# Inverse norms of a streaming attention step: from a row in DRAM to a column spread by TensorE

**Profiler page.** One profiled execution on the slowest core, in us unless ns is written; L12 is line 12 of the kernel. 1 busy time (PEld: TensorE's weight loads), 2 busy tenths in 40 slices (PEclk: granted clock), 3 DMA queues, 4 the chain that ended last, 5 costly groups with the idle time before them and its releaser, 6 DMA issues. The chain is left out here.

```text
span 845.8 us, 13204 instructions; the slowest of 8 cores (822.4 to 845.8 us)
## 1 busy us (share of the span) xinstructions
PE 730.7 (86%) x4882; PEld 686.9 (81%) x4882; DVE 523.0 (62%) x996; ACT 460.6 (54%) x836; POOL 179.0 (21%) x266
## 2 busy tenths in 40 slices
PE   4489977599839599897879999999799999999995
PEld 4469877598839499895458989999799999999995
DVE  3543786468618599857369783448466666644542
ACT  5513444247719567897735556566565555534430
POOL 1264544245404067562000010000100000000000
PEclk9889999789969599998889999999899999999998
DMA  8847669657682656634627230000184555555521
GB/s 258 256 94 80 82 91 97 87 82 93 103 106 65 191 142 185 178 101 137 164 61 233 45 76 1 26 2 1 41 292 148 180 174 174 180 176 176 172 92 53
DMA packets 45743, 103.52 MB, mean 122 GB/s; under 512 B 10624, under 2 KB 25136, under 8 KB 45040
## 3 DMA queue, kind: packets, MB, share of 16 engines
q1 hardware_dynamic: 42832, 94.90, 46.6%
q0 software_dynamic: 2848, 7.79, 3.3%
HBM read 88.13 MB, written 13.42 MB: 120 GB/s over the span
## 5 line engine op out<-in xcount | busy, mean ns | idle before, releaser
L643 PE MATMUL vacc<-vw_hi,vhi 128*128 128x352 f32 (+1 forms) x272 | 92.0, 338 | 10.4 <-DVE vlo L832 10.4
L643 PE MATMUL vacc<-vw_lo,vhi 128*128 128x352 f32 (+1 forms) x272 | 90.9, 334 | 0.0
L643 PE MATMUL vacc<-vw_hi,vlo 128*128 128x352 f32 (+1 forms) x272 | 90.7, 333 | 0.0
L2058 PE MATMUL facc<-fa_hi,fw_hi 128*128 128x272 f32 x256 | 74.4, 291 | 0.0
L2058 PE MATMUL facc<-fU_hi,fw_hi 128*128 128x272 f32 x256 | 74.2, 290 | 0.0
L2058 PE MATMUL facc<-fa_hi,fw_lo 128*128 128x272 f32 x256 | 74.1, 289 | 0.0
L2058 PE MATMUL facc<-fU_hi,fw_lo 128*128 128x272 f32 x256 | 74.1, 289 | 0.0
L2058 PE MATMUL facc<-fU_lo,fw_hi 128*128 128x272 f32 x256 | 73.7, 288 | 0.0
L2058 PE MATMUL facc<-fa_lo,fw_hi 128*128 128x272 f32 x256 | 73.7, 288 | 0.0
L1164 PE MATMUL kacc<-kx_hi,kw_hi 128*128 128x416 f32 x160 | 60.2, 376 | 14.8 <-DVE kw_lo L1222 11.1
L2174 DVE TENSOR_TENSOR fw_lo<-fw_raw,fw_hi 128x1024 fp32r<-128x1024 f32 x42 | 51.4, 1224 | 34.4 <-ACT fw_hi L2130 34.4
(11 more groups left out here) (292 smaller groups left out, 1993.5 us busy)
## 6 DMA issues: line engine op xcount, KB each, us to landing
fw_raw<-w_blocks SPq DMA_DIRECT2D x42, 512.0 KB, 3.9
S_all<-w_blocks SPq DMA_DIRECT2D x30, 512.0 KB, 4.0
vraw<-x_tiles SPq DMA_DIRECT2D x17, 512.0 KB
DTn<-x_groups SPq DMA_DIRECT2D x40, 208.0 KB, 3.3
values<-vz POOLq DMA_DIRECT2D x16, 352.0 KB, 15.6
keys<-late SPq DMA_DIRECT2D x20, 208.0 KB, 2.0
pV<-values SPq DMA_DIRECT2D x4, 1024.0 KB, 14.2
vraw<-w_queries SPq DMA_DIRECT2D x7, 512.0 KB
```

Source lines behind the costliest of these rows:

```text
L643: mm = pe.matmul(acc[u % 3][0:rows, 0:HALF_Z], xs[i % 2][:, c, 0:rows], ws[:, c, cols], start=(c == 0 and j == 0), stop=(c == DC - 1 and j ...
L2058: mm = pe.matmul(acc[u % ACC][:, 0:T], w[s % WR][:, c, :], a, start=first and i == 0, stop=last and i == 2)
```

**Starting point.**

- measured times, us: 861.82 (median), 854.53, 893.18
- profiled execution, span of its slowest core (core 1): 845.8 us
- spans of the eight cores: 822.4 to 845.8 us
- granted TensorE clock, mean of core 1: 0.936
- busy share of the span: PE, DVE, ACT, POOL: 86%, 62%, 54%, 21%
- DMA, mean over the span: 103.52 MB, 122 GB/s

**Task.**

```python
D_MODEL = 1024; SEQ = 2048; N_META = 16; DEC_SEQ = 16   # 2064 prompt rows, and 16 of the core's stream
EPS = 1e-6

def _rmsnorm(x, g):
    x32 = x.astype(jnp.float32)
    y = x32 * lax.rsqrt(jnp.mean(x32 * x32, axis=-1, keepdims=True) + EPS)
    return (y * g.astype(jnp.float32)).astype(x.dtype)

def _project(h, g, w_in, kn_g, kn_b):
    z = _rmsnorm(h, g) @ w_in
    qa, ka, va, qi, ki, wi, qb, kb, vb = jnp.split(z, cuts, axis=-1)
    ki = _layernorm(ki, kn_g, kn_b)
    ...
```

**Change tried.** Each tile is loaded twice: turned, for the products, and as 128 plain rows of 4 KB, into three row buffers. ScalarE squares the plain rows and sums them along the free dimension in the same instruction. GpSimd turns the sum into the factor with two instructions, two tiles ahead. The folds, the one-column matmuls, ScalarE's reading of their sums and the store to DRAM are gone. The factors and the identity matrix stay on the chip over both phases; in the key phase TensorE multiplies each tile's column of factors, broadcast to 128 columns, with a part of the identity (20 small matmuls in all, into a PSUM bank of their own), and ScalarE copies the 416 columns to where the loads put them before.

```diff
             def load_item(i):
                 if i >= SPARE_FROM:
-                    if i - SPARE_FROM < 2:
-                        sp.wait_ge(s_mean, TILES)
+                    sp.wait_ge(s_ss, RT + TILES)
...
-                if FIRST <= i - 2 < FIRST + TILES:
-                    sp.wait_ge(s_square, i - 2 - FIRST + 1)
...
+            def load_tile_rows(n):
+                u = RT + n
+                sp.wait_ge(s_ss, u - ROW + 1)
+                sp.dma_start(x_row[u % ROW][0:rows_of(n), :], x_rows[at(n):at(n) + rows_of(n), :]).then_inc(s_row[u % ROW], 16)
...
             for n in range(TILES):
                 load_item(tile_item(n) + 2)
+                if n + 2 < TILES:
+                    load_tile_rows(n + 2)
...
-            def fold_squares(n):
-                sq = squares[n % 2]
-                pool.wait_ge(s_square, n + 1)
-                for f in range(FOLDS):
-                    half = D_MODEL >> (f + 1)
-                    if f > 0:
-                        pool.wait_ge(s_folded, FOLDS * n + f)
-                    pool.tensor_tensor(sq[:, 0:half], sq[:, 0:half], sq[:, half:2 * half], ALU.add).then_inc(s_folded, 1)
-
-            def inverse_tile(n):
-                rows = rows_of(n)
-                v = rms[0:rows, RT + n:RT + n + 1]
-                pool.wait_ge(s_mean, n + 1)
-                pool.tensor_tensor(v, v, const[0:rows, 2:3], ALU.pow).then_inc(s_rms, 1)
-                pool.wait_ge(s_rms, RT + n + 1)
-                pool.dma_start(rinv[at(n):at(n) + rows, :], v).then_inc(s_rv, 16)
...
+            def inverse_rms(i):
+                rows = own_rows[i] if i < RT else rows_of(i - RT)
+                v = rms[0:rows, i:i + 1]
+                pool.wait_ge(s_ss, i + 1)
+                pool.tensor_scalar(v, ss[0:rows, i:i + 1], 1.0 / D_MODEL, EPS, ALU.mult, ALU.add).then_inc(s_eps, 1)
+                pool.wait_ge(s_eps, i + 1)
                 pool.tensor_tensor(v, v, const[0:rows, 2:3], ALU.pow).then_inc(s_rms, 1)
...
-                if b == 1 and n + 1 < TILES:
-                    mm = sum_rows(n + 1, u)
                 mm.then_inc(s_acc, 1)
...
             def square_tile(n):
-                if n < 2:
-                    act.wait_ge(s_ss, RT)
-                else:
-                    act.wait_ge(s_mean, n - 1)
-                act.activation(squares[n % 2][:, :], raw_of(tile_item(n)).rearrange("p c f -> p (c f)"), ACT.Square)\
-                    .then_inc(s_square, 1)
+                u, rows = RT + n, rows_of(n)
+                act.wait_ge(s_row[u % ROW], 16 * (u // ROW + 1))
+                act.activation(x_row[u % ROW][0:rows, :], x_row[u % ROW][0:rows, :], ACT.Square,
+                               accum_out=ss[0:rows, u:u + 1]).then_inc(s_ss, 1)
...
                 act.wait_ge(s_acc, u + 1)
-                if n + 1 < TILES:
-                    beside = rows_of(n + 1)
-                    act.activation(rms[0:beside, RT + n + 1:RT + n + 2], acc[u % 3][0:beside, SUM_AT:SUM_AT + 1],
-                                   ACT.Identity, bias=const[0:beside, 1:2], scale=1.0 / D_MODEL).then_inc(s_mean, 1)
...
-            def load_rb(g):
-                if g >= 2:
-                    sp.wait_ge(s_kf, (g - 1) * KBLK)
-                sp.dma_start(RB[g % 2], rinv[key_group(g), 0].partition_broadcast(P))\
-                    .then_inc(s_rb[g % 2], 16)
...
+            def spread_factors(g):
+                cols = key_group(g)
+                if g > 0:
+                    pe.wait_ge(s_rb, g)
+                for t in range(cols.start // P, -(-cols.stop // P)):
+                    a, z = max(cols.start, t * P), min(cols.stop, (t + 1) * P)
+                    rows = min(P, ROWS - t * P)
+                    mm = pe.matmul(factors[:, a - cols.start:z - cols.start],
+                                   rms[0:rows, rms_at(t):rms_at(t) + 1].to_broadcast([rows, P]),
+                                   idn[0:rows, a - t * P:z - t * P], start=True, stop=True)
+                mm.then_inc(s_spread, 1)
+
+            spread_factors(0)
             for s in range(STEPS):
                 g, b = divmod(s, KBLK)
+                if b == 1 and g + 1 < GROUPS:
+                    spread_factors(g + 1)
...
+            def take_factors(g):
+                act.wait_ge(s_spread, g + 1)
+                if g == 0:
+                    act.wait_ge(s_wlo, W_EARLY * DC)
+                if g >= 2:
+                    act.wait_ge(s_kf, (g - 1) * KBLK)
+                act.activation(RB[g % 2], factors[:, 0:TG], ACT.Copy).then_inc(s_rb, 1)
```

More of the change, by code:

```diff
@@ L228, in close, with project_values @@
         ins.then_inc(s, 1)
-def project_values(nc, x_tiles, x_groups, xqT, xq, w_values, w_queries, w_idx, gain, gain_sb, s_gain, q_scale, kn_gb, ident, cache_ki,
-                   z_out, rinv, qS, qT, KA, S_all, dist_early, w_keys, DTn, late, OT,
+def project_values(nc, x_tiles, x_rows, x_groups, xqT, xq, w_values, w_queries, w_idx, gain, gain_sb, s_gain, q_scale, kn_gb, ident, idn, rms, cache_ki,
+                   z_out, qS, qT, KA, S_all, dist_early, w_keys, DTn, late, OT,
                    choice, s_zst):
@@ L281, in project_values @@
         kn = sb("kn", [P, 2, DH])
-        idn = sb("idn", [P, P])
         const = sb("const", [P, 4])
-        ss = sb("ss", [P, RT])
-        rms = sb("rms", [P, RT + TILES])
+        ss = sb("ss", [P, RT + TILES])
         ln = sb("ln", [P, 2, DH])
@@ L290, in project_values @@
         tps = ps("tps", [P, 2, P])
-        squares = x_row[0:2]
-        SUM_AT = 500
         LG = [ps(f"LG{i}", [P, 2, 512]) for i in range(2)]
@@ L309, in project_values @@
         s_ss, s_eps, s_rms = sem("s_ss"), sem("s_eps"), sem("s_rms")
-        s_square, s_folded, s_mean = (sem(n) for n in ("s_square", "s_folded", "s_mean"))
-        FOLDS = 3
-        s_rv, s_rq, s_rb = sem("s_rv"), sem("s_rq"), sem("s_rb")
+        s_rq, s_rb = sem("s_rq"), sem("s_rb")
         s_acc, s_take, s_take_act = sem("s_acc"), sem("s_take"), sem("s_take_act")
@@ L473, in _ @@
             load_item(tile_item(0))
+            load_tile_rows(0)
             load_item(tile_item(1))
+            load_tile_rows(1)
             sp.dma_start(ck_raw, cache_ki).then_inc(s_ck, 16)
@@ L497, in _ @@
             sp.wait_ge(s_zst[1], 16 * (TILES // 2))
-            sp.wait_ge(s_rv, 16 * TILES)
             for i in range(2):
@@ L555, in _ @@
                     send_queries(k)
-            fold_squares(0)
-            inverse_tile(0)
+            inverse_rms(RT)
+            inverse_rms(RT + 1)
             for n in range(TILES):
                 rows = rows_of(n)
-                if n + 1 < TILES:
-                    fold_squares(n + 1)
                 pool.wait_ge(s_var, n + 1)
@@ L568, in _ @@
                     send_queries(FIRST - 1)
-                if n + 1 < TILES:
-                    inverse_tile(n + 1)
+                if n + 2 < TILES:
+                    inverse_rms(RT + n + 2)
             for k in range(FIRST, QBLK):
@@ L611, in head_weights @@
                                        start=(c == 0 and i == 0), stop=(c == DC - 1 and i == 2))
-                mm = sum_rows(0, u)
                 mm.then_inc(s_acc, 1)
[L615 to L622, removed]
             def turn_weights():
@@ L914, in head_weights @@
                 dve.wait_ge(s_acc, WEIGHTS_USE + 1)
-                dve.tensor_scalar(rms[0:rows_of(0), RT:RT + 1], acc[WEIGHTS_USE % 3][0:rows_of(0), SUM_AT:SUM_AT + 1], 1.0 / D_MODEL, EPS,
-                                  ALU.mult, ALU.add).then_inc(s_mean, 1)
                 dve.tensor_copy(WT[:, :], acc[WEIGHTS_USE % 3][0:H_I, 0:OWN]).then_inc(s_take, 1)
@@ L998, in project_values, with project_keys @@
     free_semaphores(nc, ph.sems)
-def project_keys(nc, x_groups, gain_sb, rinv, w_keys, dist_late, k_out, K, S_all, DTn, DTf, late, OT, QBs, preloads, cache_kb,
+def project_keys(nc, x_groups, gain_sb, idn, rms, rms_at, w_keys, dist_late, k_out, K, S_all, DTn, DTf, late, OT, QBs, preloads, cache_kb,
                  choice, s_st):
@@ L1029, in project_keys @@
         near_junk = ps("near_junk", [P, 3 * 512])
+        factors = ps("factors", [P, 512])
         s_dt, s_q0, s_pre = (sem(n) for n in ("s_dt", "s_q0", "s_pre"))
         s_w = [sem(f"s_w{i}") for i in range(KBLK - W_EARLY)]
-        s_rb = [sem(f"s_rb{i}") for i in range(2)]
+        s_spread, s_rb = sem("s_spread"), sem("s_rb")
         s_x = [sem(f"s_x{i}") for i in range(RAW)]
@@ L1095, in _ @@
             sp.dma_start(DTf[:, :], dist_late).then_inc(s_dt, 16)
-            sp.wait_ge(s_wlo, W_EARLY * DC)
-            load_rb(0)
-            load_rb(1)
             def store(s):
@@ L1124, in _ @@
                     sp.dma_start(dst, src).then_inc(s_pre, 16)
-                if b == 0 and 1 <= g < GROUPS - 1:
-                    load_rb(g + 1)
                 if s == STEPS - 3:
@@ L1205, in _ @@
                     split_w(b, c)
+                if b == W_EARLY:
+                    take_factors(0)
```

(20 more changed lines are left out.)

**Predicted.** TensorE was taken to bound the value and key phases. Terms of -16, -4, +4 and +3 us gave -13 us, and about 3 us more from earlier query weights gave -16 us: 846 us, range 828 to 867 us.

**Outcome.** The changed kernel takes 791.18 us (median of five runs, 785.93 to 802.07), against 854.53 to 907.27 us for the kernel before in the five runs beside it (the first three of them are those shown ahead of the prediction). The ratios and their intervals leave out the runs and cores that a lower granted clock disturbed, while the median given for a kernel keeps all of its runs.

A forecast was written before the change was run, and what follows sets the result against it.

The forecast's parts named there:

- the stores of the factors and their reload: Stores to DRAM and their reload: said to leave no TensorE wait in the profile rows, so counted as nothing.
- the folds' own: Tile loop: of 25.3 us TensorE waited for GpSimd's folds, 16 us counted as gained.
- the one-column matmuls: Tile loop: TensorE spent 5.4 us in these matmuls after the folds; 4 us counted as gained.
- The last query blocks: Last query weights loaded once the squares are done: about 3 us gained, out of 16.9 us waited for them.
- The second loads: Tile loop: 8.9 MB more loaded, with roughly one tile of slack; 3 us lost to later tiles.
- its rival: Tile loop bound by loads, DMA share 1.04, low-part waits up 25 us, about 871 us; slower by over 2%: chance 0.15.
- The spreading matmuls: Key loop: 20 matmuls at 272 ns, about 5 us at most, counted as 4 us lost with overlap.

**Why the prediction was wrong.**

The direction was right and the size was wrong: about 16 us of gain were forecast, and the measured ratio is 0.9205 (0.914 to 0.927), about 70 us. The forecast counted what TensorE waits for by the names in the profile, and gave nothing to a small store that slowed every other transfer.

**The step that failed** is the sentence that the stores of the factors and their reload leave no TensorE wait in the rows, so that nothing is counted for them. These stores are the main cause of the outcome. With the store alone taken out of the kernel before, it took 803.65 us, 0.9152 (0.9085 to 0.9218) of the time before; with the store alone put back into the changed kernel, it took 917.45 us where the kernel before took 880.97 us; a store of 512 bytes from each partition at the same places left it at 791.86 us. The harmful store, 128 words of 4 bytes that lie side by side in DRAM, one from each partition, is waited for by nothing inside the loop. What it harms are the other transfers: the 352 KB store of the values landed 15.9 us after its issue with it and 4.5 us in the changed kernel, and the mean load packet of 4,096 bytes took 758 ns with it and 201 ns without, at the same median of 159 ns (core 4, 60 to 160 us). In the profile that stood as waits with other names: a wait for GpSimd's folds, a wait for VectorE's low part, a DMA share of 0.69 at only 91 GB/s.

**What the folds cost.** The prediction took 16 of the 25.3 us of waits for folds as the folds' own. With the store left out of the kernel before and the folds kept, TensorE on the same core waited 12.2 us for them, 9.5 us of that once, before the first tile; in the changed kernel the loop there starts at 33.4 us where it started at 44.0. Folds on a buffer that nobody reads, put back into the changed kernel, cost 11 us of time, and the low parts of the tiles came later behind them. Everything but the store was forecast at 13 us net: 16 and 4 us less for the folds' waits and the one-column matmuls, 4 and 3 us more for the spreading and the second loads. Measured on one chip, 12 us lie between 803.65 us, with the store left out and the folds kept, and 791.86 us, the faster of two runs of the changed kernel with the harmless 512-byte store; it is 16.5 us by the mean span of cores 4 to 7 (797.4 against 780.9 us). That the sum comes so near is in part luck: the folds' own waits were taken about 4 us too high, and the 3 us for the second loads did not show.

**The last query blocks.** 3 us were forecast from earlier loads of their weights. The part between the last tile product and the first key product fell from 54.0 to 35.9 us on core 1, and its waits for low parts from 16.9 to 3.7 us. But with the store alone left out, and the loads asked for as before, the part is already 35.5 us long. The earlier loads gave nothing; the gain is the store's. In the trace of before, the last load of query weights was issued at 228.3 us, 7 us after three others, and its split began at 250.7 us, 22 us later; in the changed kernel it was issued at 176.5 us, again 7 us after three others, and its split began at 182.3 us, 6 us later.

**The second loads.** The prediction counted 3 us for them, and its rival let the DMA share grow in step with the bytes, 0.69 to 1.04, to 871 us. Both read the share as use of a fixed capacity. It is the time that packets take, stalls included: the changed kernel moves 193 GB/s at 0.59 in the tile loop, where 91 GB/s had cost 0.69. The loads of the rows landed in 4.9 us, and none of TensorE's waits of 1 us or more in the value phase names ScalarE's squares or the factors. What the rival feared, a loop bound by its loads, does come true where the packed store is put back into the changed kernel: 0.94 busy at 103 GB/s between 60 and 160 us, and 30.2 us of waits for the tiles' low parts.

**The spreading matmuls** were priced low: 4 to 5 us forecast, 7.0 us busy in the trace, which has 40 matmul records for the 20 matmuls, and 2.9 us waited for ScalarE's copy. It hardly showed in the time: the key loop on core 1 is 106.3 us long against 106.8 us.

**The clock** was left out of the sum and adds to the gain. After a pause of TensorE in the tile loop of before the granted clock fell from 1.00 to 0.50, 1.2 of 2.4 GHz, and the matmuls ran at half speed until it came back (busy us of the engines, granted clock, DMA share, GB/s):

```profile
146.00:148.00 2.00, 0.00 (x0) 0.00 (x0) 0.63 (x2) 0.64 (x3) 0.00 (x0) 0.75 1.24 92
148.00:150.00 2.00, 0.77 (x3) 0.80 (x4) 1.86 (x6) 0.40 (x3) 0.00 (x0) 0.50 0.43 41
150.00:152.00 2.00, 2.00 (x8) 2.00 (x7) 1.25 (x5) 0.00 (x0) 1.08 (x2) 0.50 0.56 101
152.00:154.00 2.00, 2.00 (x9) 2.00 (x9) 1.90 (x5) 0.00 (x0) 1.22 (x3) 0.55 0.99 143
154.00:156.00 2.00, 2.00 (x14) 2.00 (x13) 1.06 (x4) 0.00 (x0) 0.00 (x0) 1.00 1.23 255
```

Eight or nine matmul records fall into 2 us, and then fourteen. As each record overlaps the next, the time between starts says it better: it is 160 ns (median) for the tile products of the loop, and 303 ns (mean) between 149 and 153.5 us, at a clock of 0.50. Of the distances between starts on core 1, those from 250 to 700 ns exceed 160 ns by 8.6 us in all before and by 1.9 us after. So, as an estimate, 7 of the loop's 39 us are the same matmuls at a higher clock. The changed loop stays at 1.00; its longest pause between the starts of two tile products is 3.0 us, where the loop before had pauses of 5.0 and 10.1 us and the clock fell to 0.50 during both.

**What could have been seen.** The warning stood in the profile of before: a DMA share of 0.69 at 91 GB/s in the tile loop, beside 0.91 at 265 GB/s in the first 40 us and 0.57 at 156 GB/s in the key loop. The row of the first 40 us (busy us of the engines, granted clock, DMA share, GB/s):

```profile
0.00:40.00 40.00, 20.21 (x126) 18.36 (x126) 19.07 (x30) 22.60 (x35) 6.29 (x49) 0.93 0.91 265
```

Per GB/s the tile loop's share was 2.2 times that of the first 40 us and 2.1 times that of the key loop, with large transfers in all three. That points to something in that stretch that slows the packets. Two kinds of transfer began and ended with it, once for each tile: the 352 KB stores of the values, and the store of the factors, by far the smallest pieces. Which of the two it was, the profile did not say; leaving one out did.

**What to carry to other kernels.**

Compare the busy share of the DMA engines with the rate, stretch by stretch: where a stretch needs twice the share for each GB/s, look for a small transfer that only this stretch has, even if nobody waits for it. A column of scalars, one 4-byte word from each partition, packed side by side into DRAM, is such a transfer; keep it on the chip, write it as rows of 512 bytes, or at least space the words (807.65 us against 917.45 us). And price a wait by leaving out each of the things that could end it late, not by the engine that its row names.

**What the runs showed of the hardware that was not expected.**

- On each core 17 stores of 512 bytes or less, 8 KB in all, cost about 8% of the kernel: 803.65 us without them, 873.27 us or more with them. While they are in the program, up to a quarter of the 4 KB load packets take over 1 us, one of them 13.9 us.
- Neither the smallness of the words nor the queue does it: the same words 512 bytes apart took 807.65 us, 512 bytes from each partition at the same places 791.86 and 806.99 us, the packed words from SyncE's queue 942.42 us. The Trainium skill, page "DMA: Bandwidth & Descriptors", section "Specifications", gives at least 512 B as the transfer size for line rate and read-modify-write below it. The runs agree only in part: 512 bytes from each partition did no harm, but the spaced words are below that size too and harmed little. No run here shows the read-modify-write.
- What happens at the memory, and whether it takes all eight cores writing such stores at once, was not measured: these runs change only what is written, where to and from which queue.
